# Delta stage: the order of merges, merge parts and fillers on TensorE

### What is the reference?

```python
lower = jnp.where(strict, jnp.einsum("nbhid,nbhjd->nbhij", kb, k) * decay, 0.0)
t_inv = lax.linalg.triangular_solve(lower + eye, jnp.broadcast_to(eye, lower.shape),
                                    left_side=True, lower=True, unit_diagonal=True)
u = t_inv @ (v * beta[..., None])
w = t_inv @ (kb * jnp.exp(g)[..., None])
...
def advance(s, u_i, w_i, kd_i, gl_i):
    v_new = u_i - w_i @ s
    s_next = s * jnp.exp(gl_i)[..., None, None] + jnp.swapaxes(kd_i, -1, -2) @ v_new
    return s_next, v_new
...
def step(s, xs):
    u_i, w_i, kd_i, gl_i, qd_i, a_i = xs
    s_next, v_new = advance(s, u_i, w_i, kd_i, gl_i)
    return s_next, qd_i @ s + a_i @ v_new
```

### Which lines change?

On TensorE, a level's order was: both merge parts, then filler and merge of direction 0, then filler and merge of direction 1. It becomes: both merge parts, filler and merge of direction 0, merge of direction 1, filler of direction 1. On VectorE, after the third level, the order of the rest of direction 1 and the two products `intra` changes from rest, intra 0, intra 1 to intra 0, rest, intra 1.

```diff
--- before.py
+++ after.py
@@ -1829,16 +1829,11 @@
                     for n in range(1, TOP + 1):
                         for d in BOTH:
                             merge_part(g, n, d)
+                        other = (turn_values, state_products, query_products, solve)[n - 1]
+                        other(g - 1, 0)
                         for d in BOTH:
-                            if n == 1:
-                                turn_values(g - 1, d)
-                            elif n == 2:
-                                state_products(g - 1, d)
-                            elif n == 3:
-                                query_products(g - 1, d)
-                            else:
-                                solve(g - 1, d)
                             merge(g, n, d)
+                        other(g - 1, 1)
                     for d in BOTH:
                         after_level(pe, "d", g, TOP, d, 0, TOP)
                     join32_part(g)
@@ -2105,9 +2100,9 @@
                             if g + 1 < NCH:
                                 bound(g + 1, 1)
                         elif n == 3:
+                            intra(g - 1, 0)
                             rest(g - 1, 1)
-                            for d in BOTH:
-                                intra(g - 1, d)
+                            intra(g - 1, 1)
                         else:
                             values(g - 1, 0)
                     for b in QUARTERS:
```

### Where does the old version spend its time?

One profiled execution on the slowest core, in us unless ns is written; L12 is line 12 of the kernel. 1 busy time (PEld: TensorE's weight loads), 2 busy tenths in 40 slices (PEclk: granted clock), 3 DMA queues, 4 the chain that ended last, 5 costly groups with the idle time before them and its releaser, 6 DMA issues. The chain is left out here.

```text
span 2649.0 us, 55526 instructions
## 1 busy us (share of the span) xinstructions
PE 2449.6 (92%) x23047; PEld 1292.9 (49%) x23047; DVE 1326.8 (50%) x2371; ACT 564.4 (21%) x1128; POOL 614.3 (23%) x798
## 2 busy tenths in 40 slices
PE   6999878889999799899999999997999999999996
PEld 3444467776444577544444444444444443343442
DVE  5666656664993688368872222256222222222321
ACT  4222222231220577411112211132000000000000
POOL 0222256552110100221011010000232322233232
PEclk8999979999999899999999999998999999999998
DMA  7111000001100000202333231341869899867633
GB/s 255 32 32 32 26 27 12 20 20 34 56 16 0 16 1 1 70 18 56 88 88 86 82 119 40 116 168 66 296 241 395 333 373 398 303 241 292 215 90 84
DMA packets 198529, 320.40 MB, mean 121 GB/s; under 512 B 13600, under 2 KB 135943, under 8 KB 198119
## 3 DMA queue, kind: packets, MB, share of 16 engines
q1 hardware_dynamic: 183011, 294.06, 30.8%
q0 software_dynamic: 15168, 23.60, 4.1%
q10 hardware_dynamic: 164, 0.05, 0.0%
HBM read 299.63 MB, written 22.50 MB: 122 GB/s over the span
## 5 line engine op out<-in xcount | busy, mean ns | idle before, releaser
L3061 DVE STREAM_TRANSPOSE rows_turned<-rows 128x256 f32<-128x256 f32 x74 | 33.0, 445 | 447.1 <-PE p_gate_up L3178 447.1
L3178 PE MATMUL p_gate_up<-region,rowsT 128*32 128x512 f32 x1688 | 189.6, 592 | 2.5 <-DMA region<-in_w_up 2.5
L3215 ACT ACTIVATE sigmoid<-p_gate_up 128x256 f32<-128x256 f32 x73 | 28.1, 385 | 736.7 <-PE p_gate_up L3178 736.7
L2533 DVE SCALAR_TENSOR_TENSOR region<-gated,taps,region 128x1024 f32<-128x1024 f32 x120 | 155.1, 1292 | 3.7
L3147 POOL DMA_INDIRECT sum_rows<-y,rows_to_add x73 | 117.6, 1611 | 155.7 <-DVE y L3242 148.9
L3178 PE MATMUL p_gate_up<-hT,rowsT 128*32 128x512 f32 x1232 | 141.7, 597 | 9.3 <-DVEq L3220 3.8
L2301 PE MATMUL p_part<-hT,w_gate 128*128 128x512 f32 x288 | 128.2, 595 | 1.0 <-ACT sum_logits L2429 1.0
L713 DVE TENSOR_REDUCE part_max<-p_scores 128x1 f32<-128x512 f32 (+3 forms) x128 | 105.2, 822 | 37.3 <-PE p_scores L577 32.4
L996 PE MATMUL banks<-hT,w_c 128*128 128x512 f32 x256 | 114.5, 597 | 5.9 <-ACT raw L1159 2.9
L3178 PEld LDWEIGHTS p_gate_up<-region,rowsT 128*32 128x32 f32 x1688 | 59.5, 110 | 117.8 <-issue 111.2
L2301 PE MATMUL p_part<-hT,w_sum 128*128 128x512 f32 x256 | 115.1, 592 | 0.0
(11 more groups left out here) (461 smaller groups left out, 4605.0 us busy)
## 6 DMA issues: line engine op xcount, KB each, us to landing
region<-in_w_down SPq DMA_DIRECT2D x48, 512.0 KB, 8.4
region<-in_w_gate SPq DMA_DIRECT2D x42, 512.0 KB, 15.5
region<-in_w_up SPq DMA_DIRECT2D x42, 512.0 KB, 16.3
hT<-in_w_gate SPq DMA_DIRECT2D x35, 512.0 KB
hT<-in_w_up SPq DMA_DIRECT2D x35, 512.0 KB
w_b<-in_w_mod SPq DMA_DIRECT2D x32, 512.0 KB, 4.0
hT<-in_w_down SPq DMA_DIRECT2D x30, 512.0 KB
w_unit<-in_w_gate SPq DMA_DIRECT2D x27, 512.0 KB, 15.7
```

What stands on the lines that cost most here:

```text
L2533: ch.run(V.scalar_tensor_tensor(o, src, tap, o, ALU.mult, ALU.add))
L3061: nc.vector.transpose(k.xm[:, :, :].rearrange("p c t -> p (c t)"), k.xg[:, :]).then_inc(s("x_taken"), 1)
L3178: last = nc.tensor.matmul(p_gu[part, :].rearrange("p (m c r) -> p m c r", m=2, r=BLK), xT[:, c, :], unit[:, :, j], start=(c == 0), stop=(c ...
```

### How fast was the old version?

| | |
|---|---|
| time, median of 3 runs | 2648.42 us (2646.31 to 2650.66) |
| profiled execution: its own time, its span | 2650.82 us, 2649.0 us |
| delta stage, 335 to 624 us of the span | 289 us |
| TensorE matmuls busy in that stretch | 239.89 us (8120 instructions) |
| VectorE, ScalarE, GpSimd busy in that stretch | 177.34, 84.06, 156.58 us |
| granted TensorE clock in that stretch | 0.91 |

### What happened to the run time?

The kernel now needs 1.2% less time.

| | before | after |
|---|---|---|
| median of 4 runs | 2649.54 us (2646.31 to 2650.89) | 2620.78 us (2617.76 to 2622.22) |
| profiled execution: its own time, its span | 2650.82 us, 2649.0 us | 2620.38 us, 2618.5 us |
| instructions | 55526 | 55526 |

The ratio of the times is 0.9882, 95% interval 0.9869 to 0.9895. The kernel got 28.8 us faster by the medians. The forecast was a gain of 18.5 us.

A forecast was written before the change was run, and what follows sets the result against it. The prediction took in-order TensorE, held up by VectorE's answers, to bound the delta stage. Of waits 12.6 + 8.6 + 4.2 + 3.1 = 28.5 us it counted 18.5: 2648.4 - 18.5 = 2629.9, say 2630 us, between 2621 and 2642.

The forecast's parts named there:

- The uncovered merge: Delta stage: direction 1's merge, last in its level, left VectorE's answer uncovered; merge parts idled 12.6 us, first join 8.6 us.
- The first solve: Fourth level: it waited 1.08 us for a decay product; with that ahead of the second rest, ready when merge parts end.
- The third kept back: About a third of 28.5 us idle, withheld: first tile lacks fillers, two lack query products, VectorE limits second level.
- the four waits of the forecast's sum: TensorE idle in the delta stage: merge parts 12.6 us, first join 8.6 us, solves 4.2 and 3.1 us for rests, decays.
- The sum: 28.5 us of idle time, about a third withheld, leaves 18.5 us on TensorE's path: 2648.4 to 2629.9 us.
- The way to slower: Later direction 1 fillers delay stores, products and state about 0.6 us in nine tiles: about 2654 us; chance of slower 0.07.

### Why it came out faster than predicted

**The main cause.** The change took away most of TensorE's waits for VectorE, and with them the spells at half clock in the last six tiles of the stage (a tile is 128 tokens, one round of the stage's loop). By the two profiled executions, the nine tiles from the first tile's join to the last one's took 267.53 us before and 242.82 us after: 16.0 us less idle time (42.88 to 26.91 us) and 8.7 us less busy time (224.65 to 215.91 us) for the same instructions. The forecast counted idle time alone; the busy time is the part that it had no term for.

**The uncovered merge: right.** The forecast said that direction 1's merge, last in its level, left VectorE's answer uncovered, and that putting it ahead of the filler would cover it. The merge parts' wait for the transposed block fell from 12.6 to 2.9 us and the first join's from 8.6 to 0.8 us. With VectorE's new order, and TensorE's new order at the fourth level alone, the kernel took 2629.4 us, where the kernel before took 2649.9 us in the same comparison. VectorE's new order alone gave 2636.1 us, so TensorE's new order is worth some 7 us at the fourth level, where the first join's wait goes, and some 9 us more at the other three.

**The first solve: right.** The solve is direction 0's filler at the fourth level. The product that it needs, which VectorE now takes ahead of the second rest, was said to be ready when the merge parts end. It was done at 479.56 us, and the solve began at 480.17 us without a wait. With TensorE's order changed and VectorE's left as it was, the solve waited 0.59 us for that product, the solves together 3.3 us over the stage, and the kernel took 2624.0 us. The two orders do not add up: alone they gave 25.9 us (TensorE's) and 13.8 us (VectorE's), together 29.1 us against the same 2649.9 us. Each alone shortens the solves' waits, and each alone leaves one spell in the last six tiles.

**The third kept back: about the right size, for another reason.** The forecast kept back 10.0 of 28.5 us of waits, among other things because VectorE's work on the next tile's bounds sits ahead of the second level's merges. It does. In the kernel after, that group took 3.35 us in one tile, and the next merge part waited 0.44 us behind it:

```profile
497.54 3.35 DVE L1963 SCALAR_TENSOR_TENSOR decay<-exp_row,minus_cum,const 128x128 f32<-128x128 f32 x4
...
501.57 0.97 PE L1766 MATMUL p_a<-d,masked 32*32 32x32 f32 x64 [0.44 <-DVE d L1996]
```

But the merge parts' waits for VectorE came to 2.9 us in all, and the four waits of the forecast's sum fell from 28.5 to 3.7 us, by 24.8 us and not by 18.5. What took the rest back were pauses in which TensorE waited for nothing that the profile shows: on merge parts and merges they grew from 9.9 to 16.1 us. Why they grew is open. So the 18.5 us stand near the 16.0 us less idle time in the nine tiles, but partly by luck.

**The sum: wrong, it lacked the clock.** The forecast treated all of TensorE's busy time as fixed and added up idle time alone. But the busy time was partly spent at the lower clock. In the last six tiles of the stage the granted clock was 0.94 or 0.95 before and 1.00 after. With VectorE's order changed alone, and TensorE's order as before, five of those tiles ran at the full clock with 25.47 us of busy time each, where the kernel before had 26.68 us at 0.94 to 0.95: 1.2 us of a tile's busy time is the clock, some 7 us in the six tiles. The change brings it to 25.11 us; the other 0.4 us is order, two merges in one row of 0.75 us in place of two of 0.45 us, as far as the rows show. The first three of the nine tiles gave nothing of this kind: their busy time was 64.6 us before and 65.3 us after, at a granted clock of 0.81, 0.94 and 0.94 before and 0.83, 0.89 and 0.85 after. The long solve, 1.99 us for a row that takes 1.13 us at the full clock, stood in the trace of the kernel before, and was not taken as a sign of the clock.

**That the waits cause the spells, and the spells cost time of their own,** was tried by filling the waits of the old order with matmuls that nobody reads. TensorE then had more to do and waited for the same answers, and the kernel still took 2644.3 instead of 2649.9 us, 0.9978 of the time (0.9966 to 0.9990), at a granted clock of 0.974 instead of 0.968. Where the spells went points to the waits that brought them. Before, four of the six spells lay on the solves. With the waits filled, and also with VectorE's order changed alone, which takes away the solves' waits and leaves those of merge parts and joins, none does, so these four go with the solves' waits. What is left, two spells and one, lies on the second level's state products; what brings those is open. The fifteen runs of the kernel before in these comparisons show the price of the clock without any edit, though not what lowered it: the run with the clock at 0.964 took 2657.5 us, and those at 0.972 and 0.973 took 2643.1 to 2644.5 us. The Trainium skill, TensorE: Matmul & The Clock Gate (Terms), puts the penalty at about the throttled time multiplied by the share of clock pulses withheld, which is half of it at 1.2 GHz. The traces agree in the order of size: a clock lower by 0.055 in 30.7 us is by this an estimated loss of 1.7 us per tile, against 1.2 us of busy time measured.

**What is not from the change.** The profiled executions differ by 30.5 us in span. The nine tiles account for 24.7 us, and 1.2 us come before the first tile's join. The last 4.6 us lie behind the last join, almost all in stages that the change does not touch. The stretch behind the last join lasted 2029.8 us before and 2025.3 us after, and between 2024.1 and 2033.7 us in single executions of four other kernels that differ from these in the delta stage alone. So 4.6 us are within the scatter, and not shown to come from the change. Of the 28.8 us between the medians, 25.9 us have a place in the stage by these two executions; the rest has none.

**The way to slower did not come about.** It was feared that the later fillers of direction 1 would delay their stores and products by about 0.6 us a tile. The solves no longer wait for their rests, and no wait of that kind shows in the kernel after, so the delay, if there was one, cost nothing that the trace shows. The measured 2620.78 us lies just below the lower end of the forecast, 2621 us; without the 8.7 us of busy time it would lie inside the range.

### What carries over to other kernels?

Where two independent chains alternate on an in-order engine, issue both of their steps that another engine must answer, and only then the work that covers the answer; work placed between the two steps covers only the first. When a wait on TensorE is removed, look at the granted clock of the same stretch as well as at the idle time: a stage with a clock of 0.95 and a matmul row that takes nearly twice its usual time holds gain that no wait shows. To tell the two apart, fill the waits with matmuls that nobody reads and see whether the time falls.

### What did the runs show of the hardware?

Short waits were enough to cost the clock. In the kernel before, no wait of a merge part, solve or join for VectorE's block, rest or decay was longer than 1.3 us, and still each of the last six tiles had a spell at the lower level, with a granted clock of 0.51 in that stretch. In all six the first solve had waited 0.84 to 1.11 us. Four had the spell on their solves, and the other two earlier, on the second level's state products. With the solves' waits filled with matmuls, no solve of these tiles took longer than 1.16 us; in the slowed ones before, eight matmuls took up to 2.08 us. A wait alone does not settle it: with TensorE's order changed alone, solves that waited 0.59 and 0.87 us ran at the full clock.

VectorE's work on the bounds was slower where GpSimd ran beside it. One of these instructions (128x128 f32, both tensors in SBUF) has a median of 347 ns and a maximum of 1356 ns in the kernel after, and the slow group above, at 497.54 us, overlaps GpSimd's masks and its scaling of the queries (0.92 to 1.32 us a row). The Trainium skill, SBUF — State Buffer (Who interferes with whom), states that a VectorE instruction with two SBUF inputs contends with a GpSimd instruction that reads SBUF; this trace agrees, with four instructions in 3.35 us beside them and four of the same in 1.13 us at 502.87 us. No run here took the GpSimd work away, so the link is seen and not tested.
